# A hybrid decoder block on eight cores: keys and normalised outputs turned by transposing transfers, the values' bias on VectorE, values of two heads in one matmul

## The chip, the cores and the metric

The kernel runs on the 8 cores of one Trainium2 chip. The batch has 8 sequences and each core computes one of them whole, without talking to the others. The metric is the device time of the slowest core in microseconds (us). Each core has TensorE (PE; its weight loads are PEld), VectorE (DVE), ScalarE (ACT), GpSimd (POOL), SyncE (SP) and 16 DMA engines that all queues share.

## The reference

Each core has x of shape (4096, 1024). The block is a half FFN with a gate, a mixer, and a second half FFN; a LayerNorm follows each:

```
x  = LN1(alpha*x + 0.5*(silu(x@Wg)*(x@Wu))@Wd)                  # d_ff = 2816
p  = x@W_in + b_in   -> q, k (8 heads x 128), v, g (8 x 256), glu_a, glu_b, gate_r, gate_c (1024 each)
q, k = rotary(q)/sqrt(128), rotary(k)
r  = retention(q, k, v), causal, in chunks of 128, with a state of 128 x 256 per head
r  = (r - mean)/sqrt(var + eps) over the head's 256 channels, times ret_gn_g
ret  = (silu(g)*r) @ w_ret_o
conv = silu(LN(conv31(glu_a*sigmoid(glu_b)) + conv_b)) @ w_conv_o
x  = LN2(alpha*x + (sigmoid(gate_r)*ret + sigmoid(gate_c)*conv) @ w_out)
x  = LN3(alpha*x + 0.5*FFN2(x))
```

v is (4096, 8, 256) and has its bias, v = x@Wv + b_v. Within a chunk the output is (masked q k^T) v + q state, and the state gains k^T v; for that last product the keys stand with their positions on the partitions.

## The kernel before

A sequence is cut into 8 tiles of 512 positions. Activations lie transposed: channels on the 128 partitions, positions along the free axis. Products are bf16 with sums in PSUM, which has eight banks of 128x512 f32; six are handed out in turn (`take`), and a bank can be taken again only when the reader of its use six places earlier is done (`freed`). Two banks (6 and 7) hold LayerNorm sums.

Phase 1 runs the first FFN (`gu`: gate and up, 16 matmuls of 128x512; `dn`: 22 matmuls for one of 8 column groups) for tiles 0 to 2 and then 3 to 5. Each tile's LayerNorm follows while the next tile's `dn` steps run: TensorE adds columns with two matmuls with ones (L567 for sums, L569 for square sums), VectorE subtracts and scales in place in `acc` or `res`, ScalarE writes a bf16 copy, and GpSimd scales the f32 residual and stores it as one transfer to `hr` (L1197). The same buffer then takes the `xT` tile after next (`load_resid` on SyncE), and `dn` on VectorE adds onto it. Weights are cast to bf16 in DRAM (`wbf`) by GpSimd's DMA in phase 1 and in tiles 0 and 1, and come in 512 KB pieces through a ring.

Then for each tile: 8 `glu` steps (VectorE writes `ust`, three buffers, at L994; SyncE stores to `udram` and loads four shifted copies to `sh` at L1313, for the convolution matmuls L590); 8 heads; gates and the output projections. A head of index h has these steps, in `head_steps`: `sc` scores of h and its keys turned by TensorE with `ident` (L628, L633; ScalarE copies them to `kzb`), `q` and `k` of h+1 with the rotation on VectorE (three operations, L1008 to L1011) and GpSimd (L1144), `ds` the state update (L643; four VectorE operations, L1036), `gg` the gate's two blocks, `o` the outputs (L656, L659) with their statistics on VectorE and GpSimd, `nm` the normalisation on ScalarE to `rtok` (L863), `v` the values of h+1 (L616, and the bias as a matmul with one row, L617), and `rt`: TensorE turns `rtok` with 8 transposes (L667) and VectorE multiplies them into `sgate` (`rgate`, L1064). At each `F` units of an FFN job of another tile are put in (`heads_with`), by costs given in `due`; the convolution's LayerNorm is spread over the heads (`spread`). All engines walk the same list of steps, so each engine's order is fixed by it.

## Time and profile before

| | us |
|---|---|
| median of 3 runs (lowest, highest) | 4069.31 (3956.33, 4130.8) |
| profiled execution, its own time | 3953.63 |
| its span on the slowest core (3) | 3952.1 |
| spans of the 8 cores | 3939.2 to 3952.1 |
| busy PE, DVE, ACT, POOL | 3769.4, 1795.9, 1250.7, 907.7 |

The page gives each engine's busy time as a share of the span. A busy PE means that matmuls were in its pipeline, where the recorded duration of one (380 ns for 128x512) overlaps that of the next; the time from one to the next is read from the starts in the timeline. The granted clock is in tenths of full speed. DMA landing times run from issue to the last byte.

### The profile page before, as it was taken

The page shows a single profiled execution, that of the slowest core. Times are in us where ns is not written, and L with a number is a line of the kernel's source. Part 1 is how long each engine was busy: PE and PEld are TensorE (multiplying, and loading weights), DVE is VectorE, ACT ScalarE, POOL GpSimd, SP SyncE. Part 2 cuts the span into 40 slices and gives each one's busy share as a digit, 9 for nine tenths or more (in the row PEclk, how much of TensorE's full clock was granted, in tenths as well). Part 3 has the DMA queues.
Part 4 walks back from the last instruction along what each step waited for, and adds up shares of the span by engine and source line. Part 5 has one row for each costly group of instructions (what it writes and reads, how often), then busy time and mean ns, then how long its engine had stood idle before and what let it go on. Part 6 is the DMA issues. An engine that isn't in the chain of part 4 may idle for free.

```text
span 3952.1 us, 61933 instructions; the slowest of 8 cores (3939.2 to 3952.1 us)
## 1 busy us (share of the span) xinstructions
PE 3769.4 (95%) x20800; PEld 1820.6 (46%) x20800; DVE 1795.9 (45%) x2752; ACT 1250.7 (32%) x1980; POOL 907.7 (23%) x850
## 2 busy tenths in 40 slices
PE   7997999779998999999999999999999999999995
PEld 3443444335444544554454455445544544554442
DVE  1225313535454554644554555445445644554432
ACT  1112211324233324432442343244325323432211
POOL 1012201322223113212311331232132113212222
PEclk9998999889999999999999999999999999999998
DMA  9588845797989858556936764584577458655551
GB/s 192 125 148 188 197 107 118 178 218 175 220 237 206 193 193 260 143 171 203 225 124 183 229 186 163 179 248 135 178 212 207 139 176 241 167 171 166 196 181 70
DMA packets 198179, 716.01 MB, mean 181 GB/s; under 512 B 22560, under 2 KB 63904, under 8 KB 185376
## 3 DMA queue, kind: packets, MB, share of 16 engines
q1 hardware_dynamic: 183120, 572.50, 49.4%
q0 software_dynamic: 12448, 122.76, 16.5%
q10 hardware_dynamic: 2304, 16.78, 1.1%
q8 instruction: 178, 2.92, 0.3%
q14 instruction: 129, 1.06, 0.1%
HBM read 695.64 MB, written 139.53 MB: 211 GB/s over the span
## 4 chain that ended last, share of the span: by engine, by line
PE 88%; DMA 4%; DVE 3%; issue 2%; SPq 1%; ACT 1%; POOL 1%; DVEq 0%; ACTq 0%; POOLq 0%
PE ps L525 61%; PE ps L556 13%; PE ps L616 6%; PE ps L590 3%; DMA U<-xT 1%; PE ps L617 1%; SPq L1313 1%; DMA U<-udram 1%; DMA hr<-U 1%; PE ps L667 1%; PE ps L705 1%; PE ps L643 1%; DMA udram<-U 1%; PE ps L659 1%; PE ps L656 1%
## 5 line engine op out<-in xcount | busy, mean ns | idle before, releaser
L525 PE MATMUL ps<-U 128*128 128x512 bf16 x11648 | 2577.8, 380 | 37.1 <-DMA U<-wall 16.4
L525 PEld LDWEIGHTS ps<-U 128*128 128x128 bf16 x11648 | 1129.8, 98 | 1382.3 <-issue 76.5
L943 DVE SCALAR_TENSOR_TENSOR U<-sgt,ps 128x512 bf16<-128x512 f32 x352 | 241.8, 687 | 904.7 <-PE ps L525 881.0
L556 PE MATMUL ps<-U 128*128 128x512 bf16 x2816 | 632.7, 385 | 7.2 <-DMA U<-wbf 4.9
L753 ACT ACTIVATE U<-ps,cv 128x512 f32<-128x512 f32 (+1 forms) x576 | 389.6, 691 | 754.1 <-PE ps L525 334.1
L556 PEld LDWEIGHTS ps<-U 128*128 128x128 bf16 x2816 | 277.7, 99 | 341.8 <-issue 28.3
L753 ACT ACTIVATE sgt<-ps 128x512 f32<-128x512 f32 x352 | 210.6, 598 | 682.9 <-PE ps L525 682.7
L1144 POOL TENSOR_TENSOR U<-U 128x512 bf16<-128x512 f32 x128 | 176.8, 1381 | 1017.7 <-DVE U L1011 1017.7
L761 ACT ACTIVATE ysq<-U 128x512 bf16<-128x512 f32 x256 | 160.5, 631 | 739.9 <-DVE U L960 275.3
L1178 POOL TENSOR_TENSOR ysum<-ysum,U 128x512 f32<-128x512 f32 x160 | 226.9, 1418 | 254.1 <-DVE U L960 132.7
L616 PE MATMUL ps<-U 128*128 128x256 bf16 x2048 | 267.4, 274 | 0.6 <-ACT U L753 0.6
L1192 POOL TENSOR_SCALAR U<-U,cv 128x512 f32<-128x512 f32 x192 | 164.7, 866 | 305.4 <-ACT U L808 265.8
L1073 DVE SCALAR_TENSOR_TENSOR U<-U,ps 128x512 f32<-128x512 f32 x128 | 87.5, 683 | 282.1 <-PE ps L525 281.0
L616 PEld LDWEIGHTS ps<-U 128*128 128x128 bf16 x2048 | 184.4, 98 | 56.5 <-issue 1.1
L1157 POOL TENSOR_TENSOR U<-U 128x512 bf16<-128x512 f32 x64 | 93.4, 1459 | 394.4 <-DVE U L1073 394.4
L986 DVE TENSOR_TENSOR U<-U,rstd 128x1024 f32<-128x1024 f32 x128 | 169.3, 1354 | 0.5 <-DVE rstd L980 0.2
L863 ACT ACTIVATE U<-ps,nmr,rs 128x256 bf16<-128x256 f32 x256 | 124.2, 566 | 140.4 <-DVE nmr L1056 129.8
L976 DVE TENSOR_TENSOR U<-U,mean 128x1024 f32<-128x1024 f32 x128 | 163.2, 1304 | 0.1
L590 PE MATMUL ps<-U 128*32 128x512 bf16 x2048 | 125.5, 388 | 22.3 <-DMA U<-udram 22.2
L935 DVE TENSOR_TENSOR qsum<-qsum,ysq 128x512 f32<-128x512 f32 x160 | 131.4, 821 | 2.9 <-ACT ysq L761 2.4
L1151 POOL TENSOR_TENSOR rs<-ve,half 128x4 f32<-128x4 f32 x64 | 71.7, 1120 | 261.8 <-DVE ve L1052 261.8
L960 DVE TENSOR_TENSOR U<-U,ps 128x512 f32<-128x512 f32 x64 | 43.9, 687 | 186.2 <-PE ps L556 186.2
(79 smaller groups left out, 2213.7 us busy)
## 6 DMA issues: line engine op xcount, KB each, us to landing
U<-wbf SPq DMA_DIRECT2D x811, 512.0 KB, 4.5
wbf<-wall POOLq DMA_DIRECT2D x89, 512.0 KB, 9.4
U<-udram SPq DMA_DIRECT2D x256, 135.0 KB, 5.9
hr<-U POOLq DMA_DIRECT2D x15, 2048.0 KB, 13.2
U<-hr SPq DMA_DIRECT2D x15, 2048.0 KB, 11.3
U<-wall POOLq DMA_DIRECT2D x33, 512.0 KB, 16.5
wbf<-U SPq DMA_DIRECT2D x33, 512.0 KB, 18.7
U<-xT SPq DMA_DIRECT2D x8, 2048.0 KB, 16.4
```

The source lines that it names most:

```text
L525: inst = e.matmul(ps[:, b, :], lhsT=w[:, k, :], rhs=src[:, k, :], start=(k == 0), stop=(k == n - 1))
L556: mm = e.matmul(ps[:, b, :], lhsT=ring[:, slot_of[g], r * P:(r + 1) * P], rhs=act[:, fc, :], start=(fc == 0), stop=(fc == NFC - 1))
L590: inst = e.matmul(ps[32 * g:32 * g + 32, b, :], lhsT=taps[:, o:o + 32], rhs=v[:, g, 4 * m:4 * m + TT], start=(m == 0), stop=(m == 7))
L616: e.matmul(o, lhsT=xbf[:, k, c * P:(c + 1) * P], rhs=w[:, k, :], start=(k == 0), stop=False)
L753: s_aev.up(e.activation(out=out, in_=in_, func=func, **kw), name)
L761: s_ysq.up(e.activation(out=ysq[:, kc % 3, :], in_=src, func=AF.Square), (ln, kc))
L943: s_un.up(e.scalar_tensor_tensor(out=act[:, fc, :], in0=sgt[:, n % NSG, :], scalar=0.5, in1=bank(name), op0=ALU.mult, op1=ALU.mult), (f, fc))
L976: s_sub.up(e.tensor_tensor(out=v, in0=v, in1=mean[:].unsqueeze(1).to_broadcast([P, 2, TT]), op=ALU.subtract), (ln, j))
L986: s_mul.up(e.tensor_tensor(out=v, in0=v, in1=rstd[:].unsqueeze(1).to_broadcast([P, 2, TT]), op=ALU.mult), (ln, j))
L1144: inst = e.tensor_tensor(out=qk[:, 2 * (h % 2) + n, :], in0=tmp[:, 2 * n, :], in1=tmp[:, 2 * n + 1, :], op=ALU.add)
L1178: s_yad.up(e.tensor_tensor(out=ysb[:] if kc == 7 else ysum[:], in0=R[:, 0, :] if kc == 1 else ysum[:], in1=R[:, kc, :], op=ALU.add), (ln, kc))
L1192: s_lnf.up(e.tensor_scalar(out=R[:, kc, :], in0=R[:, kc, :], scalar1=cvc(g, kc), scalar2=cvc(b, kc), op0=ALU.mult, op1=ALU.add), (ln, kc))
```

## The change

- **Values.** The value projections of heads h and h+1 (h even) are one step of 4 banks x 8 matmuls of 128x512, and the weight pieces are laid out for pairs. Heads 0 and 1 are done ahead of the heads, the others at odd h. The bias matmul is gone. VectorE takes each bank in two operations (scale, and an added bias row `bvs`, which is spread over the partitions and scaled once at the start). Before, ScalarE took them.
- **Keys and outputs.** `rtrans`, the key transposes, `ident` and ScalarE's copy to `kzb` are gone. ScalarE issues a transposing transfer from `qk` to `kzb` (`ktrans`, 128x512 bf16) behind the gate of the next head, and one from `rtok` to `rtr` (128x1024 bf16) behind the normalisation. `dstate` on TensorE and `rgate` on VectorE wait for them.
- **Units in the heads.** The shares are by head now (`SHARE`).
- **Residuals.** Stores and loads of a residual tile go in four quarters, with a semaphore each; LayerNorm's steps in phase 1 are spread over 5 steps instead of 8.
- **Convolution's input.** `ust` has 8 buffers that lie in the FFN job's `act3[0]`; VectorE's FFN products of the first 8 chunks wait for their stores. The first three loads of `sh` stand two `glu` steps later.

```
-    ps += [_blk(Wv, h * DV, DV) for h in range(H)]
+    for h in range(0, H, 2):
+        pair = _blk(Wv, h * DV, 2 * DV)
+        ps += [pair[:, 0:PC], pair[:, PC:2 * PC]]
...
+SHARE = (13, 7, 20, 12.5, 20, 12.5, 20, 27)
...
+        s = [("sc", t, h), ("q", t, h + 1), ("F",), ("ds", t, h), ("k", t, h + 1), ("F",), ("gg", t, h + 1, 0), ("o", t, h),
+             ("gg", t, h + 1, 1), ("nm", t, h)]
+        return s + ([("v", t, h + 1)] if h % 2 else []) + [("F",), ("rt", t, h), ("F",)]
...
-            due += 10 if h < 2 else 17 if h + 1 < H else 27
+            due += SHARE[h]
...
-            seq += spread(main, side, 3, 8)
+            seq += spread(main, side, 3, 5)
...
-            if 1 <= cc <= NSH:
-                main.append(("ush", t, cc - 1))
+            if 3 <= cc < 3 + NSH:
+                main.append(("ush", t, cc - 3))
...
+        ust = at(28672, 2048)
...
+                    g = [piece(t, PB["v"] + h), piece(t, PB["v"] + h + 1)]
+                    w = [wv(g[0], 0, 4, 2 * DV), wv(g[1], 0, 4, 2 * DV)]
+                    for c in range(4):
+                        b = take(("v", t, h, c))
+                        for k in range(8):
+                            inst = e.matmul(ps[:, b, :], lhsT=xbf[:, k, c * P:(c + 1) * P], rhs=w[k // 4][:, k % 4, :],
+                                            start=(k == 0), stop=(k == 7))
+                        s_grp.up(inst, ("v", t, h, c))
...
-                    e.wait_ge(s_kzb.s, s_kzb[t, h])
-                    e.wait_ge(s_aev.s, s_aev["v", t, h, 1])
+                    e.wait_ge(d_kt.s, d_kt[t, h])
+                    e.wait_ge(s_dev.s, s_dev["v", t, h - h % 2, 3])
...
                 def norm(t, h):
...
-                        e.wait_ge(s_grp.s, s_grp[("rt", t, h - 1) if h else ("rt", t - 1, 7)])
+                        e.wait_ge(d_rt.s, d_rt[(t, h - 1) if h else (t - 1, 7)])
...
+                    e.wait_ge(s_aev.s, s_aev["o", t, h, 3])
+                    if (t, h) != (0, 0):
+                        e.wait_ge(s_gate.s, s_gate[(t, 2 * h - 1) if h else (t - 1, 15)])
+                    d_rt.up(e.dma_start_transpose(out=rtr, in_=rtok.rearrange("p a b -> p (a b)")), (t, h), 16)
+
+                def ktrans(t, h):
+
+                    e.wait_ge(s_kadd.s, s_kadd[t, h])
+                    if (t, h) != (0, 0):
+                        e.wait_ge(s_grp.s, s_grp[("ds", t, h - 1, 1) if h else ("ds", t - 1, 7, 1)])
+                    d_kt.up(e.dma_start_transpose(out=kzb, in_=qk[:, 2 * (h % 2) + 1, :]), (t, h), 16)
...
-                        vproj(*a)
+                        if a[2] == 1 and a[1] > 0:
+                            ktrans(a[0], a[1])
+                    elif kind == "v" and a[1] == 0:
+                        ktrans(a[0], 0)
...
+                    if fc < 8 and f in JOB:
+                        e.wait_ge(d_us[fc].s, 16 * (JOB.index(f) + 1))
...
-                    elif oc == 0:
-                        by = d_la if R is acc else d_ls
+                    elif oc % 2 == 0 and f != ("2", 7):
+                        by = (d_la if R is acc else d_ls)[oc // 2]
                         e.wait_ge(by.s, by[f])
...
-                    if n >= NSH:
-                        e.wait_ge(d_us[n % NSH].s, 16 * (n // NSH))
-                    s_dev.up(e.scalar_tensor_tensor(out=ust[:, n % NSH, :], in0=tmp[:, 2 * (cc % 2) + 1, :], scalar=1.0,
+                    s_dev.up(e.scalar_tensor_tensor(out=ust[:, cc, :], in0=tmp[:, 2 * (cc % 2) + 1, :], scalar=1.0,
...
+                def vproj(t, h):
...
+                    for c in range(4):
+                        name = ("v", t, h, c)
+                        e.wait_ge(s_grp.s, s_grp[name])
+                        for j in range(2):
+                            inst = e.scalar_tensor_tensor(out=vbf[:, 4 * j + c, :], in0=bank(name)[:, j * DV:(j + 1) * DV],
+                                                          scalar=cvc("vs", h + j), in1=bvs[:, (h + j) * DV:(h + j + 1) * DV],
+                                                          op0=ALU.mult, op1=ALU.add)
...
-                    name = ("rt", t, h)
-                    e.wait_ge(s_grp.s, s_grp[name])
+                    e.wait_ge(d_rt.s, d_rt[t, h])
...
-                    if kc == 7 and ln != ("2", 7):
-                        e.wait_ge(s_lnf.s, s_lnf[ln, 7])
+                    if kc % 2 and ln != ("2", 7):
+                        e.wait_ge(s_lnf.s, s_lnf[ln, kc])
                         to = {"1": hr, "2": hr2, "3": outT}[kind]
-                        (d_sa if R is acc else d_ss).up(e.dma_start(out=to[t], in_=R[:]), ln, 16)
+                        (d_sa if R is acc else d_ss)[kc // 2].up(
+                            e.dma_start(out=to[t, :, kc - 1:kc + 1, :], in_=R[:, kc - 1:kc + 1, :]), ln, 16)
...
+                def load_resid(by, to, src, key, free=None, kept=None):
+
+                    for j in range(4):
+                        if free is not None:
+                            e.wait_ge(free[0][j].s, free[0][j][free[1]])
+                        if kept is not None:
+                            e.wait_ge(kept[0][j].s, kept[0][j][kept[1]])
+                        by[j].up(e.dma_start(out=to[:, 2 * j:2 * j + 2, :], in_=src[:, 2 * j:2 * j + 2, :]), key, 16)
```

Order on TensorE from the end of the outputs of head 2 in tile 0 (`L656`/`L659` before, `L655` in the change) to the state update of head 3 (`L643`, `L639`). Before, with the last of four value groups (L616, L617):

```order
L616 MATMUL ps<-U 128x256 x8
L617 MATMUL ps<-bvb,ones 128x256
L525 MATMUL ps<-U 128x512 x16
L667 MATMUL ps<-ident,U 128x128 x8
L525 MATMUL ps<-U 128x512 x16
L628 MATMUL ps<-U 128x128 x4
L633 MATMUL ps<-ident,U 128x128 x4
L525 MATMUL ps<-U 128x512 x24
L643 MATMUL ps<-U 128x256 x4
```

And in the change:

```order
L655 MATMUL ps<-U 128x256
L530 MATMUL ps<-U 128x512 x40
L629 MATMUL ps<-U 128x128 x4
L530 MATMUL ps<-U 128x512 x24
L639 MATMUL ps<-U 128x256 x4
```

The values, their bias and both sorts of transposes (L667, L633) are gone from between these two steps, and one gate block and two FFN units (40 matmuls) stand between the outputs and the next scores.

Order on ScalarE at the same place, before (L863 is the normalisation, the two L753 behind it the values, L851 the keys' copy):

```order
L753 ACTIVATE sgt<-ps 128x512
L753 ACTIVATE U<-ps,cv 128x512 x2
L863 ACTIVATE U<-ps,nmr,rs 128x256 x4
L753 ACTIVATE U<-ps,cv 128x512 x2
L753 ACTIVATE sgt<-ps 128x512 x2
L848 ACTIVATE U<-U 128x256
L851 ACTIVATE U<-ps 128x512
```

And in the change:

```order
L738 ACTIVATE sgt<-ps 128x512 x2
L738 ACTIVATE U<-ps,cv 128x512 x2
L852 DMA_TRANSPOSE U<-U 128x4x128
L839 ACTIVATE U<-ps,nmr,rs 128x256 x4
L845 DMA_TRANSPOSE U<-U 128x8x128
L738 ACTIVATE sgt<-ps 128x512 x2
L828 ACTIVATE U<-U 128x256
```

The keys' transfer (L852) stands ahead of the normalisation (L839), and the outputs' transfer (L845) directly behind it; two evacuations of values and one of keys are gone.

Order on VectorE in the change, from the statistics of head 2 (L1057) through the gate products (L1065) to the reciprocal of the convolution's LayerNorm (L971):

```order
L1057 SCALAR_TENSOR_TENSOR nmr<-mv,rs 128x4
L967 TENSOR_TENSOR U<-U,mean 128x1024
L934 SCALAR_TENSOR_TENSOR U<-sgt,ps 128x512
L1065 SCALAR_TENSOR_TENSOR U<-U,cv 128x512 x2
L967 TENSOR_TENSOR U<-U,mean 128x1024
L934 SCALAR_TENSOR_TENSOR U<-sgt,ps 128x512
L1020 TENSOR_TENSOR U<-ps,mskb 128x512
L971 RECIPROCAL rstd<-var 128x512
```

It is the order of before at this place; what moved is what L1065 reads, `rtr` in SBUF instead of PSUM. Behind an odd head (3) the values of the next pair stand ahead of the gate products:

```order
L1053 TENSOR_SCALAR ve<-mv,cv 128x4
L1057 SCALAR_TENSOR_TENSOR nmr<-mv,rs 128x4
L977 TENSOR_TENSOR U<-U,rstd 128x1024
L1010 SCALAR_TENSOR_TENSOR U<-ps,cv,bvs 128x256 x8
L1065 SCALAR_TENSOR_TENSOR U<-U,cv 128x512 x2
L934 SCALAR_TENSOR_TENSOR U<-sgt,ps 128x512
L1020 TENSOR_TENSOR U<-ps,mskb 128x512
```

These eight operations (L1010) are new on VectorE.

## Rows read from the trace of the kernel before

**Rows 1.** The page: busy share of TensorE; its granted clock in 40 slices, in tenths; the main DMA queue (packets, MB, share of 16 engines).

```profile
PE 3769.4 (95%) x20800; PEld 1820.6 (46%) x20800; DVE 1795.9 (45%) x2752; ACT 1250.7 (32%) x1980; POOL 907.7 (23%) x850
...
PEclk9998999889999999999999999999999999999998
...
q1 hardware_dynamic: 183120, 572.50, 49.4%
```

**Rows 2.** Windows (PE, PEld, DVE, ACT, POOL busy; clock; DMA share; GB/s): tile 3; tile 0.

```profile
1784.00:2142.00 358.00, 354.83 (x2072) 175.38 (x2071) 183.10 (x297) 129.01 (x205) 86.42 (x71) 1.00 0.66 185
825.00:1060.00 235.00, 219.17 (x1410) 112.14 (x1409) 116.16 (x213) 81.53 (x135) 54.30 (x57) 0.98 0.89 193
```

**Rows 3.** Timeline of TensorE in tile 2 (start us, duration us, what).

```profile
1569.09 1.04 PE L616 MATMUL ps<-U 128*128 128x256 bf16 x8
...
1573.84 0.40 PE L628 MATMUL ps<-U 128*128 128x128 bf16 x4
...
1574.30 1.89 PE L525 MATMUL ps<-U 128*128 128x512 bf16 x8
...
1658.44 0.61 PE L667 MATMUL ps<-ident,U 128*128 128x128 bf16 x8
1658.88 3.40 PE L525 MATMUL ps<-U 128*128 128x512 bf16 x15
```

**Rows 4.** Waits of TensorE and, last, VectorE (total us, times, longest).

```profile
PE ps L569 <- DVE ysq L935: 44.1, 3, 23.5
PE ps L590 <- DMA U<-udram: 22.2, 4, 8.5
...
PE ps L628 <- POOL U L1144: 15.6, 1, 15.6
PE ps L667 <- ACT U L863: 13.8, 33, 1.7
PE ps L525 <- DVE U L1011: 12.2, 16, 1.1
...
DVE U L994 <- DMA udram<-U: 35.4, 9, 6.7
```

**Rows 5.** Timeline of TensorE behind the two waits for square sums.

```profile
368.01 31.10 PE L556 MATMUL ps<-U 128*128 128x512 bf16 x132
...
734.38 30.54 PE L556 MATMUL ps<-U 128*128 128x512 bf16 x132
```

**Rows 6.** The chain that ended last (start us, us, what), two stretches.

```profile
335.41 16.85 DMA hr<-U
...
352.32 13.71 DMA U<-xT
...
1458.31 62.16 PE ps L525 x288
```

**Rows 7.** Groups by line and form (busy us, mean ns, idle before).

```profile
L1036 DVE SCALAR_TENSOR_TENSOR U<-U,ps 128x256 f32<-128x256 f32 x256 | 107.5, 420 | 44.3 <-PE ps L643 18.7 <-DVE U L1036 12.3
...
L980 DVE RECIPROCAL rstd<-var 128x512 f32<-128x512 f32 x32 | 107.2, 3350 | 22.9 <-ACT var L782 22.9
...
L1008 DVE SCALAR_TENSOR_TENSOR U<-ps,cv,U 128x512 f32<-128x512 f32 x128 | 95.1, 743 | 48.0 <-PE ps L525 47.2 <-DVE U L994 0.6
```

**Rows 8.** Timelines of TensorE and ScalarE, tile 2, head 2.

```profile
1648.50 1.89 PE L525 MATMUL ps<-U 128*128 128x512 bf16 x8
...
1652.80 1.94 ACT L863 ACTIVATE U<-ps,nmr,rs 128x256 bf16<-128x256 f32 x4 [1.62 <-PE ps L617]
```

**Rows 9.** DMA issues (KB each, median us to landing): 825:1060, 1570:1760, whole run.

```profile
U<-udram SPq DMA_DIRECT2D x20, 135.0 KB, 15.2
...
U<-udram SPq DMA_DIRECT2D x20, 135.0 KB, 4.5
...
mskb<-mask SPq DMA_DIRECT2D x1, 64.0 KB, 2.3
```

**Rows 10.** Timeline of GpSimd at the end.

```profile
3934.45 0.60 POOL L1197 DMA_DIRECT2D outT<-U  x1 [0.99 <-POOL U L1192]
```

More of the change, by code:

```diff
@@ L447, in _emit @@
         d_c = [dmas["c%d" % i] for i in range(NCS)]
-        d_us = [dmas["us%d" % i] for i in range(NSH)]
+        d_us = [dmas["us%d" % i] for i in range(8)]
         d_sh = [dmas["sh%d" % i] for i in range(NSH)]
@@ L605, in vproj @@
                 def vproj(t, h):
-                    g = piece(t, PB["v"] + h)
-                    w = wv(g, 0, 8, DV)
-                    if t == 0 and h == 0:
-                        e.wait_ge(d_bv.s, 16)
-                    for pr in range(2):
-                        b = take(("v", t, h, pr))
-                        for j in range(2):
-                            c = 2 * pr + j
-                            o = ps[:, b, j * DV:(j + 1) * DV]
-                            for k in range(8):
-                                e.matmul(o, lhsT=xbf[:, k, c * P:(c + 1) * P], rhs=w[:, k, :], start=(k == 0), stop=False)
-                            inst = e.matmul(o, lhsT=ones[0:1, :], rhs=bvb[0:1, h * DV:(h + 1) * DV], start=False, stop=True)
-                        s_grp.up(inst, ("v", t, h, pr))
-                    used(g, ("v", t, h, 1))
+                    g = [piece(t, PB["v"] + h), piece(t, PB["v"] + h + 1)]
[6 more added lines that the diff above has]
+                        s_grp.up(inst, ("v", t, h, c))
+                    used(g[0], ("v", t, h, 3))
+                    used(g[1], ("v", t, h, 3))
                 def scores(t, h):
@@ L833, in gg @@
                     evac(name, sgate[:, 2 * h + eb, :], bank(name), AF.Silu, bias=cvc("bg", 2 * h + eb))
-                def vproj(t, h):
-                    for pr in range(2):
-                        name = ("v", t, h, pr)
-                        o = 4 * (h % 2) + 2 * pr
-                        evac(name, vbf[:, o:o + 2, :].rearrange("p a b -> p (a b)"), bank(name), AF.Copy, scale=cvc("vs", h))
                 def scores(t, h):
@@ L1246, in _ @@
                         lno(*a)
+                    if kind == "dn" and a == (("1", 1), 0):
+                        e.wait_ge(d_bv.s, 16)
+                        for h in range(H):
+                            v = bvs[:, h * DV:(h + 1) * DV]
+                            s_bvs.up(e.tensor_scalar(out=v, in0=v, scalar1=cvc("vs", h), scalar2=None, op0=ALU.mult), h)
                     if kind == "dn" and a == (("1", 3), 0):
@@ L1265, in _ @@
                 assert k == len(CAST_ORDER), k
-                e.wait_ge(d_sa.s, d_sa.n)
-                e.wait_ge(d_ss.s, d_ss.n)
+                for j in range(4):
+                    e.wait_ge(d_sa[j].s, d_sa[j].n)
+                    e.wait_ge(d_ss[j].s, d_ss[j].n)
             @block.sync
@@ L1299, in store_u @@
                 def store_u(t, cc):
-                    n = 8 * t + cc
                     e.wait_ge(s_dev.s, s_dev["gb", t, cc])
-                    d_us[n % NSH].up(e.dma_start(out=udram[cc, :, UPAD + t * TT:UPAD + (t + 1) * TT], in_=ust[:, n % NSH, :]), n, 16)
+                    d_us[cc].up(e.dma_start(out=udram[cc, :, UPAD + t * TT:UPAD + (t + 1) * TT], in_=ust[:, cc, :]), t, 16)
                 def load_sh(t, cc):
@@ L1404, in _ @@
                             load_job(t + 1)
-                e.wait_ge(d_sa.s, d_sa.n)
-                e.wait_ge(d_ss.s, d_ss.n)
+                for j in range(4):
+                    e.wait_ge(d_sa[j].s, d_sa[j].n)
+                    e.wait_ge(d_ss[j].s, d_ss[j].n)
     return nc
```

114 lines of the change are left out of this document (40 added, 74 removed).

## The prediction

> **What bounds the kernel now.** I read the page's busy shares first: TensorE is busy for 3769.4 of 3952.1 us and its granted clock is at full level nearly throughout [rows 1]. Then the windows by stage: in the middle tiles (tile 3 is shown) it is busy 354.83 of 358 us at clock 1.00, VectorE 183 and ScalarE 129 us [rows 2]. There any TensorE time that is removed comes off the end, as long as nothing makes TensorE wait. Then the waits of TensorE: it stands idle in few places, and the long ones are named [rows 4]. So I add up (a) TensorE time removed, (b) the waits that go, (c) the waits that come. The base is the profiled execution's own time, 3953.6 us. The median of the three runs is 4069.31 and their lowest 3956.33; the sum is made against 3953.6, which agrees with the lowest.
>
> **TensorE work removed.** Values: a head's four blocks (8 matmuls of 128x256 and one one-row bias matmul each) start at 1569.09 and end at 1573.84, 4.75 us [rows 3]; 64 heads cost 304.0. Now two heads take 32 matmuls of 128x512. 288 such matmuls in a row take 62.16 us [rows 6], 0.216 us each, so a pair costs 6.91 us and 32 pairs 221.0. Gain 83.0 us. Turning of the outputs: 8 transposes from 1658.44 to 1658.88 [rows 3], 0.44 us, x64 = 28.2. Turning of the keys: four 128x128 matmuls of scores and four transposes fill 1573.84 to 1574.30 [rows 3], so the four transposes take half of it, 0.23 us, x64 = 14.7. Together 125.9 us.
>
> **Waits that go.** TensorE's transposes of the outputs wait 13.8 us for ScalarE's normalisation [rows 4]; TensorE no longer stands in that path: -13.8. The waits for `ysq` (44.1 in all, of which one 23.5 and one 20.4 [rows 4]) are the residual's round trip: in the chain the store of `hr` as one 2 MB piece (16.85 us) is followed by the load of `xT` (13.71 us), both before VectorE may add the first output column [rows 5, 6]. VectorE is stuck behind that load, so its square sums are late. In quarters, the first load waits for a quarter's store alone, and a quarter is then needed every two down steps (9.5 us). LayerNorm's steps also come closer together. The first quarter can be back some 8 us after its rows are ready, which is before TensorE gets there. I take 5 us for what is left: -38.9. After each of these waits the clock is lower (an 8 and a 9 in its row [rows 1]): 132 matmuls take 31.10 and 30.54 us [rows 5] instead of 28.5 at 0.216; -4.6 more. The 15.6 us wait for `qk` at tile 0 [rows 4] is VectorE waiting for stores of `ust` (three buffers, 35.4 us of such waits [rows 4]); there are eight now, and the wait for them moves to the job's FFN products, over 20 us later: -15.6. The 22.2 us that the convolution waits for copies out of `udram` [rows 4] stay: the ring has still three buffers, and copies for channels 3 to 7 are issued where they were; the first three are issued two channels later (7 us), covered by the four later GLU channels and the projections of head 0: 0. The last store: issued at 3934.45 as 2 MB, the span ends at 3952.1 [rows 10]; the last quarter lands sooner but three more issues stand ahead of it on GpSimd: -8. Sum so far: -125.9 - 13.8 - 38.9 - 4.6 - 15.6 - 8.0 = -206.8, giving 3746.8.
>
> **Work that is added or moved off TensorE.** The values' bias and scale: 8 VectorE operations of 128x256 for each pair, 0.42 us each by a like form that reads PSUM [rows 7], 3.4 us in the 6.9 us that TensorE needs for the pair; VectorE gains 107 us in all and has 357 - 183 = 174 us idle per tile [rows 2]. Hidden, 0, and ScalarE loses its evacuations. If VectorE were full there, each pair would cost 3.4 us. The two gate products read SBUF instead of PSUM: 0.7 us each as before. Weight pieces come in pairs and are held 2 us longer: 0. Two transfers per head go out from ScalarE's queue, 128 KB for the keys and 256 KB for the outputs. Issuing holds ScalarE for under 1 us as far as rows of its kind show; it is a third busy: 0. The key transfer is issued a full step sequence ahead of the state update (over 10 us) and hidden. The output transfer isn't.
>
> **The new wait.** VectorE takes `rgate` in order, so it now stands still until the transfer has landed, and behind it stand the FFN product, the mask of the scores and the rotation, which free TensorE's banks. T is the end of the output matmuls. In tile 2, head 2, T = 1648.5; ScalarE ends the normalisation at 1654.74 [rows 8], T+6.2. With issue and a landing time L the gate products end at T + 7.7 + L. In even heads no value projection stands between any more (4.75 us of cover lost). TensorE reaches the step that needs the bank of the rotated query at T+16.2: gate 1.73 (8 matmuls), FFN unit 3.46 (16), unit 3.46, scores 0.23, query 1.73, unit 3.46, state 0.44, key 1.73. VectorE frees that bank after 3.6 us more (a product and a mask of 0.69 each in the trace, and three operations of 743 ns for the rotation [rows 7]), in head 2 after 8.2, as a subtraction and the reciprocal (3350 ns [rows 7]) stand there. So the wait is L - 0.3 us in head 2, L - 4.9 in heads 4 and 6, and about L - 4.5 in head 0 with its square sums; none in odd heads, where a pair of values (6.9 us) comes in between.
>
> L isn't in the trace. Bounds: below, a 64 KB load on idle queues, 2.3 us; above, 15.2 us for the 135 KB copies in tile 0 [rows 9]. In tile 2 the same copies land in 4.5 us [rows 9]; that is the nearest row in size and load, and with twice the bytes I take 5 us for tiles 2 to 7. For tiles 0 and 1 (DMA share 0.89 in tile 0 [rows 2]) I take 9 us, a little under the middle of 4.5 and 15.2, as the backlog there is in SyncE's queue and not in ScalarE's. That gives 4.7 + 0.5 + 2 x 0.1 = 5.4 us a tile, x6 = 32; and 8.7 + 4.5 + 8.2 = 21.4, x2 = 43. 12.2 us of waits at this place exist already (for L1011 [rows 4]) and are part of them: net +63. The Trainium skill, "Advanced Engine Details and Errata", section "X-Bar Transpose (TRN2)", holds that transposing transfers run as fast as ordinary ones, which would support 5 us; no row here shows one.
>
> **Forecast: 3746.8 + 63 = 3810 us**, 3.6% faster. With L at 2.3 throughout it is 3751.
>
> **Rival B, the transfer is slow piece by piece.** If it is cut into pieces of 256 bytes (one partition's run in a 128x128 block), the outputs are 1024 pieces. The queue's mean packet takes 0.171 us of one of 16 engines (49.4% of 16 x 3952 us over 183120 packets [rows 1]): 1024 x 0.171 / 16 = 10.9 us. Then a tile loses 10.6 + 6.4 + 12.0 = 29 us, x6 = 174, and tiles 0 and 1 with 15 us 45.4 each: 3746.8 + 174 + 91 - 12 = **4000**. For it: that price is a row's. Against: that mean is of packets of 3.1 KB. The Trainium skill, "VectorE: DVE Perf Modes", section "The three transpose paths", gives a 128x128 block 1309 ns by the crossbar and 390 ns on TensorE, and would leave the turn on TensorE; eight blocks one after another would be an estimated 10.5 us, and the sum some 3990.
>
> **Rival C, slower: the DMA engines fill up.** Pieces at the same price for keys and outputs are 16.4 us of all engines per head, 131 us a tile on top of 0.66 x 358 = 236 [rows 2]: more than the new tile of 342 us has. Then landing times become those of tile 0 everywhere, 15 to 20 us, a tile loses 45 to 65 us, and the time is 4100 to 4260, say **4180**. It decides from L = 13 on, where the sum passes 2% slower. For it: tile 0 shows what 0.89 does to a landing. Against: the price is an upper bound.
>
> **Rival D, the early waits stay.** In the stretches before them the queues are full, and quarters may come back as late as the whole did; the 43.5 and 15.6 us stay: **3869**.
>
> **Chances.** Forecast 0.62, B 0.18, C 0.13, D 0.07. B is nearer than its price says, as 5 us and 10.9 us are both from rows of other transfers. 2% is about what a measurement of this kernel can tell from no change. Faster by over 2% is under 3875, which is L under 8: the forecast and half of D, 0.66. Within 2%: B and the rest of D, 0.21. Slower: C, 0.13. The range 3730 to 4000 reaches below to L = 2.3 with nothing left of the early waits (3746), and a little more at the last store, and above to the centre of B; it leaves out C and a third of B.
>
> **What would show it.** Busy TensorE near 3640 us; 32 value matmuls in 6.9 us; no wait over 6 us around 350 and 720 us; no 15.6 us wait before the first scores; landing times of the two transposing transfers (5 us expected, over 8 means B, over 13 C); VectorE's waits at `rgate` and TensorE's waits for the rotation, most in head 2 of each tile and none in odd heads; the DMA share of the middle tiles at 0.7 at most. The forecast is wrong if L exceeds 8 us in the middle tiles, or if ScalarE is held by issuing a transfer for over 2 us, since its evacuations stand behind it.

## The result, and the profile after

| | before | changed |
|---|---|---|
| median of the runs beside each other, us | 4100.06 (10 runs, 3953.17 to 4554.17) | 4018.85 (9 runs, 3998.87 to 4541.31) |
| profiled execution, its own time | 3953.63 | 4010.67 |
| its span, slowest core | 3952.1 | 4009.1 |
| spans of the 8 cores | 3939.2 to 3952.1 | 3957.3 to 4009.1 |
| granted clock of the cores | 0.981 to 0.983 | 0.962 to 0.969 |

The ratio of the runs is 1.0136, 95% interval [1.0113, 1.0158]: the change makes the kernel 1.4% slower. (In some runs one die's clock is far lower than the other's, which is why the medians read otherwise; ratios and the fastest runs named below leave such runs out.) The forecast was 3810; against the base of the sum, 3953.6, the ratio gives 4007. The miss is 197 us.

The page of the changed kernel, which answers to [rows 1]: busy time of each engine, granted clock in 40 slices, packets, and the queues of SyncE (q1) and ScalarE (q10).

```profile
PE 3688.4 (92%) x18752; PEld 1678.7 (42%) x18752; DVE 1883.8 (47%) x3008; ACT 1130.2 (28%) x1788; POOL 981.6 (24%) x924
PEclk9998999988998989999999999999999999999998
DMA packets 320550, 741.47 MB, mean 185 GB/s; under 512 B 127152, under 2 KB 168496, under 8 KB 313648
q1 hardware_dynamic: 193056, 572.50, 47.8%
q10 hardware_dynamic: 104704, 41.96, 5.6%
```

TensorE's busy time fell by 81.0 us, from 3769.4, yet the span grew by 57.0: TensorE now stands idle for 320.7 us where it stood for 182.7. The clock row has five 8s ahead of its last slice (before, three), four of them between 800 and 1500 us, where tiles 0 and 1 are worked on and weights are cast. ScalarE's queue has gone from 2304 packets to 104704. That is 800 more for each of the 128 transposing transfers. By their bytes (128 and 256 KB) these are 512 pieces of 256 bytes for the keys, 1024 for the outputs, and some 32 others.

Where TensorE waits, over the whole program (waiting line, releaser and its line: us in total, times, longest):

```profile
PE ps L639 <- DVE U L934: 96.8, 15, 16.2
PE ps L639 <- DMA U<-U: 66.7, 8, 19.9
PE ps L530 <- DVE U L999: 38.6, 20, 3.4
PE ps L574 <- DVE ysq L924: 24.5, 2, 24.3
PE ps L572 <- POOL ysb L1180: 24.1, 6, 9.8
```

L639 is the state update `ds`. It waits for the keys' transfer itself (66.7 us, eight times: head 0 of each tile), and for a bank that VectorE frees with the FFN product L934 or the rotation L999 (96.8 and 38.6 us; the rotation L999 holds up the next projection, L530). VectorE is late there because it stands at `rgate` (L1065) for the outputs' transfer. The row of VectorE's waits:

```profile
DVE U L1065 <- DMA U<-U: 298.1, 51, 19.3
```

The costliest group (busy us in total, mean ns of one, idle time before) is most of the FFNs' and projections' matmuls:

```profile
L530 PE MATMUL ps<-U 128*128 128x512 bf16 x11648 | 2619.1, 385 | 61.9 <-DVE U L999 38.6
```

Head 0 of tile 2 in TensorE's timeline, and the state update of head 1 (at 1691.95) with the projection behind it (start, duration, what; in brackets the idle time before it and what ended it):

```profile
1640.01 7.07 PE L616 MATMUL ps<-U 128*128 128x512 bf16 x32
1646.91 0.39 PE L629 MATMUL ps<-U 128*128 128x128 bf16 x4
...
1661.22 1.01 PE L639 MATMUL ps<-U 128*128 128x256 bf16 x4 [6.79 <-DMA U<-U]
...
1691.95 1.19 PE L639 MATMUL ps<-U 128*128 128x256 bf16 x4 [2.86 <-DVE U L934]
1694.74 3.54 PE L530 MATMUL ps<-U 128*128 128x512 bf16 x8 [1.60 <-DVE U L999]
```

Beside it ScalarE's issues (L852 is the keys' transfer, L845 the outputs', the first row LayerNorm's 1 MB store `hb`) and VectorE at the gate products:

```profile
1637.64 0.33 ACTq L796 DMA_DIRECT2D hb<-U  x1
1643.35 1.25 ACTq L852 DMA_TRANSPOSE U<-U  x1
1679.34 1.23 ACTq L845 DMA_TRANSPOSE U<-U  x1
...
1689.19 1.41 DVE L1065 SCALAR_TENSOR_TENSOR U<-U,cv 128x512 bf16<-128x512 bf16 x2 [11.47 <-DMA U<-U]
```

The values of a pair take 6.90 us from start to start, as worked out. The keys' transfer is issued at 1643.35, 11 us before TensorE stops for it at 1654.43, and TensorE goes on at 1661.22. The outputs' transfer is issued at 1679.34, 9.85 us before the gate products. The trace's transfers of the stretch 1637 to 1661, and then of the stretch 1679 to 1689 (how many, KB each, median us from issue to landing):

```profile
U<-wbf SPq DMA_DIRECT2D x5, 512.0 KB, 16.0
hb<-U ACTq DMA_DIRECT2D x1, 1024.0 KB, 14.2
U<-U ACTq DMA_TRANSPOSE x1, 17.5
...
U<-U ACTq DMA_TRANSPOSE x1, 9.7
```

And by stage, tile 3 and the heads of tile 0, whose stretches of before are in [rows 2] (TensorE, its weight loads, VectorE, ScalarE, GpSimd busy; granted clock, DMA share, GB/s):

```profile
1784.00:2142.00 358.00, 343.41 (x1817) 157.69 (x1816) 196.28 (x332) 113.87 (x181) 91.99 (x78) 0.98 0.69 195
825.00:1060.00 235.00, 180.52 (x982) 80.41 (x975) 108.63 (x212) 59.15 (x99) 43.09 (x45) 0.88 0.79 173
```

In the middle tile the removed work is seen (354.83 us busy before, 343.41 now), but the tile's pitch is the same, some 358 us: 14.8 us of waits stand there (6.5 for the keys of head 0, the rest behind `rgate`), where 3.1 stood before, and the clock is 0.98 and not 1.00. In tile 0 TensorE is busy for 77% of the stretch. From the first scores of one tile to those of the next, tiles 0 and 1 took 434.4 and 413.6 us where they took 378.5 and 371.5, so 98 us are lost there; tiles 2 to 6 took 350.8 to 357.8, and before 356.2 to 357.9. The whole loss falls in tiles 0 and 1; in the later ones the waits eat up the gain. The store of a residual's first quarter in phase 1 and the load behind it, in the chain of waits at 326 us, answer to the first rows of [rows 6]:

```profile
325.97 13.47 DMA hr<-U
339.51 28.80 DMA U<-xT
```

The other three quarters were loaded from 344.70, 352.01 and 354.58 on, each behind its own store, and landed 24.9, 18.8 and 17.5 us later: within 4 us of the first. The DMA share of the stretch 325 to 370 is 0.98.

### The profile page after: what moved, and what is told of

Same layout as the page of the kernel before. It is cut to its first block, busy times and chain, and to the rows that moved or that the text cites. A ratio compares the mean times of both kernels' runs of the same rounds, so it can differ in the third digit from the quotient of the medians.

```text
span 4009.1 us, 58237 instructions; the slowest of 8 cores (3957.3 to 4009.1 us)
## 1 busy us (share of the span) xinstructions
PE 3688.4 (92%) x18752; PEld 1678.7 (42%) x18752; DVE 1883.8 (47%) x3008; ACT 1130.2 (28%) x1788; POOL 981.6 (24%) x924
## 3 DMA queue, kind: packets, MB, share of 16 engines
q10 hardware_dynamic: 104704, 41.96, 5.6%
## 4 chain that ended last, share of the span: by engine, by line
PE 72%; DMA 12%; DVE 5%; issue 5%; POOL 3%; ACT 2%; DVEq 0%; ACTq 0%; POOLq 0%; SPq 0%
PE ps L530 52%; PE ps L561 12%; DMA U<-U 10%; PE ps L616 3%; PE ps L595 2%; POOL U L1194 2%; DMA U<-xT 2%; ACT U L839 1%; DVE U L967 1%; DVE rstd L971 1%; POOL rs L1153 1%; PE ps L639 1%; PE ps L692 1%; PE ps L655 1%; PE ps L652 1%
## 5 line engine op out<-in xcount | busy, mean ns | idle before, releaser
L530 PE MATMUL ps<-U 128*128 128x512 bf16 x11648 | 2619.1, 385 | 61.9 <-DVE U L999 38.6
L530 PEld LDWEIGHTS ps<-U 128*128 128x128 bf16 x11648 | 1144.3, 99 | 1458.0 <-issue 165.9
L561 PE MATMUL ps<-U 128*128 128x512 bf16 x2816 | 617.5, 380 | 3.2 <-DVE U L934 2.3
L934 DVE SCALAR_TENSOR_TENSOR U<-sgt,ps 128x512 bf16<-128x512 f32 x352 | 241.7, 687 | 700.8 <-PE ps L530 632.8
L738 ACT ACTIVATE U<-ps,cv 128x512 f32<-128x512 f32 (+1 forms) x448 | 302.3, 685 | 734.4 <-PE ps L530 319.7
L561 PEld LDWEIGHTS ps<-U 128*128 128x128 bf16 x2816 | 275.3, 98 | 332.3 <-issue 7.5
L1194 POOL TENSOR_SCALAR U<-U,cv 128x512 f32<-128x512 f32 x192 | 192.4, 1007 | 269.1 <-ACT U L793 228.1
L1065 DVE SCALAR_TENSOR_TENSOR U<-U,cv 128x512 bf16<-128x512 bf16 x128 | 91.0, 753 | 298.1 <-DMA U<-U 298.1
L616 PE MATMUL ps<-U 128*128 128x512 bf16 x1024 | 227.3, 379 | 2.6 <-ACT U L839 2.6
L639 PE MATMUL ps<-U 128*128 128x256 bf16 x256 | 46.7, 301 | 164.8 <-DVE U L934 96.8
L832 ACT ACTIVATE U<-U 128x768 bf16<-128x768 f32 x64 | 54.0, 843 | 456.2 <-DVE U L1037 456.2
L839 ACT ACTIVATE U<-ps,nmr,rs 128x256 bf16<-128x256 f32 x256 | 123.7, 563 | 131.2 <-DVE nmr L1057 131.2
L616 PEld LDWEIGHTS ps<-U 128*128 128x128 bf16 x1024 | 99.7, 98 | 124.9 <-issue 6.0
L1037 DVE SCALAR_TENSOR_TENSOR U<-U,ps 128x256 f32<-128x256 f32 x256 | 107.5, 420 | 90.3 <-PE ps L639 65.1
```

Source lines behind the costliest of these rows:

```text
L530: inst = e.matmul(ps[:, b, :], lhsT=w[:, k, :], rhs=src[:, k, :], start=(k == 0), stop=(k == n - 1))
L561: mm = e.matmul(ps[:, b, :], lhsT=ring[:, slot_of[g], r * P:(r + 1) * P], rhs=act[:, fc, :], start=(fc == 0), stop=(fc == NFC - 1))
L616: inst = e.matmul(ps[:, b, :], lhsT=xbf[:, k, c * P:(c + 1) * P], rhs=w[k // 4][:, k % 4, :], start=(k == 0), stop=(k == 7))
L738: s_aev.up(e.activation(out=out, in_=in_, func=func, **kw), name)
L839: s_aev.up(e.activation(out=rtok[:, c, :], in_=bank(("o", t, h, c // 2))[:, (c % 2) * DV:(c % 2 + 1) * DV], func=AF.Identity, bias=nmr[:, ...
L934: s_un.up(e.scalar_tensor_tensor(out=act[:, fc, :], in0=sgt[:, n % NSG, :], scalar=0.5, in1=bank(name), op0=ALU.mult, op1=ALU.mult), (f, fc))
```

## The experiments

All are timed beside the kernel before on the same chip; a ratio is to that kernel. Lines differ from kernel to kernel, so each reading names the step.

**One part at a time.** The kernel got two predicates; where one is false, keys or outputs are turned on TensorE as before. All the rest of the change stays (values, residuals, convolution's input, shares).

```
 v_only        kt_dma: False      rt_dma: False
 kt_dma_only   kt_dma: True       rt_dma: False
 rt_dma_only   kt_dma: False      rt_dma: True
 mix           kt_dma: t > 1 and h > 0
               rt_dma: t > 1 and h not in (0, 2)
```

> Both transposes go back to TensorE (keys copied by ScalarE, outputs multiplied from PSUM by VectorE); values by pairs, their bias on VectorE, quarters of residuals, eight ust buffers and the shares of the change stay. Theory W (the loss comes from VectorE and TensorE waiting for the transposing transfers where the queues are full, plus the lower clock behind such waits): the 83 us of the values, 15.6 us at the first scores and some 8 us at the end come through, the transposes cost 43 us again and some 20 to 30 us of waits for the normalisation: 3840 to 3880 us against 3953 before, and a mean clock back at 0.98. Rival V (the values on VectorE and their pairing cost what is lost): no faster than 3950.

Measured: ratio 0.9796 [0.9662, 0.9930], fastest run 3880.87 us at clock 0.984 to 0.989. That is as expected, though the interval is wide.

> As the change, but the outputs are turned by TensorE; only the keys go by transposing transfers. Theory W: against v_only 15 us of TensorE time less, and the wait for the key transfer of head 0 of each tile comes (66.7 us over eight tiles in the change, with some 15 us of lower clock behind it): 3900 to 3950. If the outputs' transfer is the only culprit: 10 to 15 us below v_only.

Measured: 0.9864 [0.9727, 1.0002], profiled time 3910.59. TensorE's two longest waits, `ds` for the keys and the turning of the outputs for ScalarE:

```profile
PE ps L661 <- DMA U<-U: 72.0, 9, 16.2
PE ps L687 <- ACT U L883: 33.6, 75, 2.1
```

The wait for the keys is there with no output transfer in the queue. So it isn't the one transfer that holds up the other. The time is as expected.

> As the change, but the keys are turned by TensorE; only the outputs go by transposing transfers. Theory W: 28 us of TensorE time less than v_only, but TensorE's wait for the second bank of the state update behind VectorE (96.8 us in the change, most of it in tiles 0 and 1) and for the rotation (38.6) stay, with the clock: 3930 to 3980. If the keys' transfer is the only culprit: 25 us below v_only.

Measured: 1.0043 [1.0002, 1.0084], profiled time 3973.01, clock 0.967 to 0.973.

```profile
PE ps L661 <- DVE U L981: 58.4, 9, 13.4
PE ps L543 <- DVE U L981: 49.4, 8, 13.1
PE ps L543 <- DVE U L1046: 23.6, 11, 3.3
```

All three are banks that VectorE frees behind `rgate`; the time is as expected. By the ratios, the keys' transfers make v_only 0.0068 slower (27 us) and the outputs' 0.0247 (98 us). Added to 0.9796 they give 1.0111, near the measured 1.0136, so the two costs add up and hardly feed each other. v_only's interval is over 1% each way, so the split is rough; that both parts lose is also what the rows of waits say.

> Transposing transfers only where they landed within 6 us or had cover in the change: keys in tiles 2 to 7 from head 1 on, outputs in tiles 2 to 7 except in heads 0 and 2; TensorE does the rest. Theory W: v_only less 42 keys' turns of 0.23 us, 36 outputs' turns of 0.44 us and their waits: 25 to 45 us below v_only, 3800 to 3850. If transfers cost wherever they stand: above v_only.

Measured: fastest run 3829.18 us, at clock 0.984 to 0.986; no ratio, but that is 170 us below the changed kernel's fastest (3998.87) and 52 below v_only's fastest (3880.87). No wait for keys is left, and the rotation costs 3.8 us in all; what is left is named by these rows:

```profile
PE ps L687 <- ACT U L883: 24.9, 57, 2.1
PE ps L608 <- DMA U<-udram: 22.1, 3, 14.0
PE ps L587 <- DVE ysq L971: 21.7, 2, 21.5
```

The keys of head 1 and later heads and the outputs of heads 1 and 3 to 7, in tiles 2 to 7, thus go by transfer and TensorE hardly waits for them. The places were chosen from the changed kernel's trace.

**Why do the transfers land late?** Four kernels change what is in the queues, from the changed kernel. The first copies the same bytes without turning them:

```
-    d_rt.up(e.dma_start_transpose(out=rtr, in_=rtok...))
+    d_rt.up(e.dma_start(out=rtr.rearrange("p a b -> p (a b)"),
+                        in_=rtok.rearrange("p a b -> p (a b)")))
     (and the keys' transfer to kzb in the same way)
```

> As the change, but the two transposing transfers are ordinary copies of the same bytes between the same buffers, in rows of 1 KB (keys) and 2 KB (outputs): 128 packets instead of 512 and 1024. Nothing is turned, so the output isn't the reference's. Theory P (a transfer of many small packets takes its turn packet by packet behind the larger packets of the other queues; 1024 packets are 64 turns on each of 16 engines): landings stay under 8 us at head 0 and in tiles 0 and 1, the waits of TensorE at the state update nearly go, 3840 to 3900 us, clock 0.98. Rival Q (the queues are full and any transfer of these bytes waits as long): 3970 to 4010 as the change. Rival K (the keys' transfer of head 0 waits for the 1 MB store of hb in its own queue): the wait at head 0 stays at 5 to 7 us per tile, the others go, 3880 to 3930.

Measured: 0.9819 [0.9797, 0.9841], profiled time 3867.56, clock 0.976 to 0.981.

```profile
PE ps L647 <- DVE U L942: 40.1, 16, 5.6
PE ps L538 <- DVE U L1007: 36.1, 23, 3.5
...
q10 hardware_dynamic: 20736, 41.95, 3.1%
```

The wait for the keys is all but gone (1.5 us, once), and the wait of `ds` behind VectorE is down from 96.8 to 40.1 us with no wait longer than 5.6 us. With the rotation's 36.1 the waits behind `rgate` are 76.2 us, the size that the forecast had for them (5.4 us a tile and 21.4 in tiles 0 and 1, 75 in all). The queue moves the same megabytes in a fifth of the packets. The time is in theory P's range. Even so the kernel is no faster than v_only (0.9796), which has the transposes' 43 us of TensorE time and next to none of these waits.

The second cuts such copies into runs of 252 bytes, so that the number of packets is nearly the changed kernel's and nothing is turned:

```
e.dma_start(out=rtr[:, :, 0:126], in_=rtok...[:, :, 0:126])
e.dma_start(out=kzb[:, :, 0:126], in_=qk...[:, :, 0:126])
```

> As plain_copies (ordinary copies in place of the transposing transfers, nothing is turned), but in runs of 252 bytes that can't be joined: 512 pieces for the keys and 1024 for the outputs, nearly the number that the transposing transfers have. Theory P (the number of pieces sets the landing where other queues are busy): landings at head 0 and in tiles 0 and 1 as in the change, TensorE waits for the keys at head 0 again, 3960 to 4010 us. Rival X (it is the transposing itself that is slow beside other traffic): as plain_copies, 3870 to 3890.

Measured: 1.0001 [0.9975, 1.0027], profiled time 3964.49, clock 0.965 to 0.971.

```profile
PE ps L647 <- DVE U L942: 83.1, 15, 15.3
PE ps L647 <- DMA U<-U: 39.4, 7, 14.2
...
q10 hardware_dynamic: 102656, 41.56, 4.3%
```

Of the 0.0317 between plain_copies and the changed kernel, 0.0182 comes with the small pieces alone, 57%. The other 0.0135 (53 us) comes with the turning. The transfers of tile 0's heads, in the stretch 825 to 1060 (outputs, then keys; the last number is the median landing in us), first in plain_copies, then in copies_small_pieces:

```profile
U<-U ACTq DMA_DIRECT2D x8, 256.0 KB, 9.2
U<-U ACTq DMA_DIRECT2D x7, 128.0 KB, 5.7
```

```profile
U<-U ACTq DMA_DIRECT2D x7, 252.0 KB, 12.3
U<-U ACTq DMA_DIRECT2D x7, 126.0 KB, 5.4
```

The outputs in small pieces land later; the keys do not in the median, 5.4 us against 5.7, and yet `ds` waits 39.4 us for them, at most 14.2. So the delay is not one of every transfer. The time is in theory P's range, at its lower end.

In the changed kernel the time from issue to gate products in tile 0 is, head by head, 17.8, 9.6, 18.1, 16.5, 12.3, 21.6, 14.5 and 13.5 us. The price of a piece is small: q10's share over its own packets is 5.6% of 16 x 4009.1 us over 104704, 34 ns, and its growth over before (4.5 points over 102400 packets) 28 ns. By that the 1024 pieces of an output transfer would take an estimated 1.8 us on 16 engines. They land 10 to 22 us after the issue, so most of that must be waiting, and no row names for what. One reading is that of turns: many small packets wait many times for a large one of another queue. The Trainium skill, "DMA: Bandwidth & Descriptors", section "Queues, rings and completion order", says that a DMA engine takes the queues that have work in turn and changes only after a whole packet. The outputs of the two copying kernels fit it (9.2 and 12.3 us for nearly the same bytes), the keys do not (5.7 and 5.4). That turns are what delays a piece was not seen in itself, and no run here shows that a packet of the profile is what that section calls one.

The changed kernel's own trace names the queue that matters. GpSimd issues its last weight cast at 1452.02, in tile 1. GpSimd's queue (q0: packets, MB, share of 16 engines) and the transposing transfers, in the stretch 1338 to 1446 and then in 1458 to 1540:

```profile
q0 software_dynamic: 256, 4.19, 27.6%
...
U<-U ACTq DMA_TRANSPOSE x6, 11.6
```

```profile
q0 software_dynamic: 5, 0.00, 0.0%
...
U<-U ACTq DMA_TRANSPOSE x5, 2.8
```

The median landing falls from 11.6 to 2.8 us when the casts stop, while SyncE's weight pieces go on (18 and 23 of 512 KB), and though the DMA share falls only from 0.71 to 0.61, and in tile 3 a share of 0.69 goes with a median of 4.2 us. A high DMA share alone does not make these transfers late.

The third kernel leaves the weight casts of the second FFN out of tiles 0 and 1:

```
-CAST_ORDER = ... + [("w", PB["F2"] + i) for i in range(NFP)]
+(loads of those pieces read the first FFN's)
```

> As the change, but the 33 casts of the second FFN's weights, most of GpSimd's DMA traffic in tiles 0 and 1, are left out, and its weight loads read the first FFN's pieces (the output isn't the reference's). If the late transfers in tiles 0 and 1 come from sharing the engines with the casts: their landings fall from 12 to 23 us to the 3 to 10 us of the later tiles, TensorE's waits at the state update fall by some 90 us, 3890 to 3930 us. If the convolution's copies and the weight loads do it alone: 3970 to 4000.

Measured: 0.9849 [0.9827, 0.9870], profiled time 3887.32, and clock 0.977.

```profile
PE ps L538 <- DVE U L1007: 42.9, 21, 3.5
PE ps L647 <- DMA U<-U: 32.5, 7, 7.1
PE ps L647 <- DVE U L942: 20.7, 11, 9.0
```

The two waits of `ds` come to 53.2 us where they were 163.5, with the transposing transfers as they are. In tile 1 the gate products now follow the issue by 10.2 us in head 0, by 8.4 in head 1, where VectorE does not wait, and by 2.9 to 5.2 in the others. So in the heads of tiles 0 and 1 two things meet: many small pieces in ScalarE's queue, and weight casts in GpSimd's (0.0287 of the ratio, 113 us, though that is also what the casts cost by themselves; the kernel before without casts was not run). The casts are not the only cause. Some casts of other weights still run in tile 0 here, and its first output transfer takes 32.7 us, longer than any in the changed kernel; and in head 0 of the tiles from 2 on, where the changed kernel casts nothing either, 19.5 us of waits for the keys are left of 33.7.

The fourth moves the 1 MB store `hb` from ScalarE's queue to GpSimd's, since keys and outputs stand behind it in head 0:

```
-  ScalarE, lno, kc == 7:  e.dma_start(out=hb[t], ...)
+  GpSimd,  lno, kc == 7:  e.dma_start(out=hb[t], ...)
```

> As the change, but the bf16 store of each LayerNorm's result (hb, 1 MB) is issued by GpSimd instead of ScalarE, so that the keys' transfer of head 0 no longer stands behind it in ScalarE's queue. Rival K: the direct wait of TensorE for the keys at head 0 (66.7 us over eight tiles) falls under 20, 3940 to 3960 us. Theory P: the store's packets still share the engines, the wait falls by a third at most, 3980 to 4010.

Measured: 1.0119 [1.0097, 1.0141], profiled time 3989.02; the wait of `ds` for the keys is still there.

```profile
PE ps L647 <- DMA U<-U: 71.7, 8, 18.4
```

The theory that the keys of head 0 stand behind `hb` in their own queue falls. Which of the other transfers makes them late from tile 2 on stays open; with whole rows in plain_copies they were in time.

**The early waits.** In mix, 21.5 us are lost to the residual load in phase 1 (VectorE waits 28.1 us for `xT`). The first kernel takes eight casts out of such stretches, from the down steps of tiles 1 and 4 to the gate and up steps of tile 4:

```
-        return 1 if t == 3 else 0
+        return 1 if t == 3 or (t == 4 and fc % 3 == 0) else 0
-    if kind == "dn" and step[1][0] == "1" and step[1][1] < 6:
+    if kind == "dn" and step[1][0] == "1" and step[1][1] in (0, 2, 3, 5):
```

> As mix, with eight weight casts moved out of the down steps of tiles 1 and 4, where the residual's quarters are stored and loaded, into the gate and up steps of tile 4. If the 21.5 us wait for square sums there is the first quarter's load sharing the engines with the casts: it falls under 8 us, and the time is 10 to 20 us below mix's 3829. If the load is late by its four quarters sharing one queue: no change.

Measured: 0.9667 [0.9650, 0.9685], profiled time 3811.49, clock 0.985 to 0.988: with late_stores, below, the fastest kernel here, 3.3% below the kernel before and 4.6% below the changed one (0.9667 / 1.0136 = 0.9537). Its longest waits are 24.3 us for ScalarE's normalisation and this one for weight pieces:

```profile
PE ps L543 <- DMA U<-wbf: 23.2, 2, 16.0
```

The wait for `ysq` is gone, and so is VectorE's wait for `xT`; the first quarter's load takes 8.2 us where it took 28.8 in the changed kernel. One wait of 16.0 us for a weight piece has come in its place. The time is 18 us below mix's fastest, where 10 to 20 were expected. From tile to tile this kernel takes 342.7 to 345.3 us in tiles 2 to 6, where the changed one takes 350.8 to 357.8.

> mix_casts_moved, but the four quarters of a residual tile are stored one after another when the last is ready, as the whole was in the kernel before; loads stay in quarters. If storing each quarter as it is ready buys the early waits: the waits for square sums in phase 1 come back by 5 to 15 us each and the last store adds some 5 us, 3825 to 3850. If moving the casts was all: 3810 to 3815.

This is mix_casts_moved with the quarters stored only once all eight columns are ready (`if kc == 7: for j in range(4): ...`). Measured: 0.9657 [0.9639, 0.9674], profiled time 3818.31.

```profile
PE ps L543 <- DMA U<-wbf: 25.6, 4, 13.3
```

No difference in the ratio. Storing the quarters early, on which the forecast's 38.9 us hung, buys nothing here. Where the casts stand does. (Loads in quarters against one whole load were not run.)

**What is a well-placed transfer worth?** The kernel v_only with the same moved casts has no transposing transfers at all.

> v_only (both transposes on TensorE) with the eight weight casts moved as in mix_casts_moved. If transposing transfers are worth it where they land early: mix_casts_moved (3810) is 25 to 45 us faster than this, so 3835 to 3865. If they only move work: 3810.

> The kernel of v_casts_moved once more, as it had no comparison of undisturbed runs (its fastest was 3871). With transposing transfers where they land early worth their issue, mix_casts_moved (ratio 0.967 to the kernel before) is 1% or more below this, which then has 0.977 to 0.982; if they bring nothing: 0.967.

Measured: no ratio in either; fastest runs 3871.26 and 3866.54 us, the latter beside a fastest run of 3943.17 of the kernel before (0.981). The first is above the 3835 to 3865 expected, so the transfers are worth more than the 25 to 45 us taken. Against 0.981, mix_casts_moved with 0.9667 is 1.4% lower, some 55 us. This comes from fastest runs, without an interval.

## Why the prediction was wrong, point by point

**What held.** TensorE's removed work: values take 6.90 us a pair, and 354.83 us of busy time in tile 3 became 343.41. (The whole is 3688.4 against 3640 forecast; the slower clock, below, has 31 of the 48.) VectorE's eight operations of a pair took 478 ns each (0.42 forecast) and cost nothing. The 15.6 us wait for `qk` behind `ust` and the 13.8 us one for ScalarE are gone, and v_only, at 3880, shows that the parts without transfers work. The way the new wait comes about was right too. TensorE waits at the step whose bank is freed behind `rgate`: in head 2 of tile 2, with 4.15 us from issue to gate products, L - 0.3 gives 3.9 us, and the wait for the rotation at 1755.92 is 3.41. In the odd heads of the later tiles it is near nothing. From issue to gate products it is 3 to 6 us in tiles 3 and 5 outside head 0, as taken, but for 8 in head 1, where VectorE comes late and doesn't wait; the median landing of all 64 output transfers is 4.3 us.

**Step "the key transfer is issued over 10 us ahead and hidden": wrong, 0 taken, 66.7 us measured.** The lead was right (11 us). The landing in head 0 was not: 17.5 us, beside LayerNorm's 1 MB store, the convolution's copies and five 512 KB weight pieces. I gave the outputs' transfer a landing time by stage and the keys' none. Tiles 0 and 1 have 33.0 of the 66.7 us, and in tile 0 the keys of head 0 landed after 24.0 us.

**Step "for tiles 0 and 1 I take 9 us": mis-sized.** Measured 10 to 22 us from issue to gate products in tile 0, and 12 to 23 in heads 0, 2, 3 and 4 of tile 1. The reason given for staying under the middle of 4.5 and 15.2 (the backlog is in SyncE's queue, not in ScalarE's) is what failed: the landing followed the casts in GpSimd's queue, 11.6 us with them and 2.8 behind the last one. Head 0 of the later tiles was mis-sized as well, 8 to 10 us (tiles 2 to 6) against 5. The waits behind `rgate` come to 96.8 + 38.6 = 135.4 us where 75 were forecast: 60 us. Of them tiles 0 and 1 have 92.0 (43 forecast) and the later ones 43.4 (32 forecast).

**Step "the first quarter can be back some 8 us after its rows": wrong, 38.9 us counted, nothing gained.** TensorE waits 48.6 us for `ysq` and `ysb` now. Of the two long waits for `ysq`, the 23.5 us one is still there with 24.3; the 20.4 us one is gone, but the waits for GpSimd's sums `ysb` grew from 3.3 to 24.1, which the forecast did not have. The first quarter of the load takes 28.8 us where the whole 2 MB took 13.71 [rows 6], with casts, weights and the other quarters beside it; without casts beside it, it takes 8.2. This was rival D, at 0.07; it is half true (the 15.6 us went).

**No step for the clock.** The sum had -4.6 us for a better clock. With 321 us of idle time TensorE's granted clock fell from 0.981 to 0.962 on the slowest core, and the same FFN and projection matmuls are 26 us longer (groups of x11648 and x2816: 2577.8 and 632.7 us before, 2619.1 and 617.5 now). With the -4.6 that is 31 us. The other kernels agree: those of the experiments whose cores have 0.976 or more are all below 0.987 in ratio, those with 0.973 or less all at 1.00 or over. Clock and waits go together there; no run has the one without the other.

**One step the other way.** The 22.2 us that the convolution waited for copies out of `udram`, taken as staying, are gone, against 5.5 us of waits for ScalarE at the same place: -17. This is luck as far as the runs show: they are 22.1 us in mix, 28.4 in rt_dma_only and 2.2 in copies_small_pieces.

**A step without cost, but wrong.** "Issuing holds ScalarE for under 1 us": it held it for at least 1.19 us each time, and for 2.9 to 6.4 us at six output transfers of tiles 0 and 1, past the 2 us that the prediction named as a sign of being wrong. TensorE's waits for ScalarE are 8.1 us in all.

The terms: 67 + 60 + 44 (48.6 less the 5 taken) + 31 - 17 = 185 of 197 us. The rest isn't placed; TensorE's busy time is some 17 us further over the forecast than the clock's term explains.

**The rivals.** B had the count of pieces right (1024 of 256 bytes) and its time, 4000, near the measured 4007. But its price was that of another queue's packet, 0.171 us, against 28 ns measured, and the middle tiles do not behave as it said (3 to 6 us, not 10.9). It would have been right for the wrong reason. C needed full DMA engines everywhere; the share in tile 3 is 0.69, and it fell. The Trainium skill, "Advanced Engine Details and Errata", section "X-Bar Transpose (TRN2)", says that a transposing transfer is as fast as an ordinary one. In tile 3 the trace agrees in part: the transposing transfers of both kinds together land in a median of 4.2 us, and plain_copies' in 2.3 (outputs) and 4.1 us (keys). Over the whole kernel it does not: 1.0136 for the turned bytes, 0.9819 for the same bytes copied, 1.0001 for nearly the same in small pieces. The prediction's other estimate, 10.5 us for eight blocks one after another, is not what a calm stretch shows: 2.8 us in the median behind the last cast.

**Left open.** What the turning itself costs beyond its small pieces (53 us of the ratio) has no row that explains it. The queue's share is 5.6% against 4.3% for nearly as many packets, so the engines are a little longer at a turned piece, but that is work and not a wait. Open too is which traffic delays the keys of head 0 from tile 2 on, and why small pieces delay some transfers and not others.

## What to carry to other kernels

A transfer put in place of work on the bounding engine needs a landing time for each stage that it runs in and for every one of the transfers, also for one that seems hidden, and the landing time depends on what all queues carry there, not on one's own queue alone. Here it was not the share of the DMA engines that told a bad stage from a good one, but whether weight casts ran in it. The same bytes in many small pieces cost more than in few large ones. Where the order of work can be chosen by stage, such a transfer pays only where its user comes later than its landing: here outside tiles 0 and 1 and the first heads of a tile. That is worth some 55 us by fastest runs, while using it everywhere costs 118 us by fastest runs (3998.87 against 3880.87) and 134 by the ratios.

## What the runs showed of the hardware

- A transposing transfer of 256 KB within SBUF is 1024 pieces of 256 bytes, an estimated 28 ns of one DMA engine each by the growth of the queue's share. The 64 of them landed 2.8 to 22.7 us after their issue, 4.3 in the median.
- Its issue holds ScalarE for 1.23 us in most cases (the keys' 1.19), and up to 6.4 us in tiles 0 and 1. A plain copy of the same bytes held it for 0.47 us.
- The landing followed the weight casts in GpSimd's queue: a median of 11.6 us with them at a DMA share of 0.71, 2.8 us behind the last one at 0.61.
- Cutting a transfer did not bring its first piece sooner: with casts beside it, the first 512 KB of a load took 28.8 us and landed within 4 us of quarters issued up to 15 us later. Without the casts it took 8.2 us.
- The granted clock of a whole kernel went with its idle time: 0.985 to 0.988 in mix_casts_moved, 0.962 to 0.969 in the changed kernel, where TensorE stands idle for 321 us.
